# Rotary rotation by SBUF copies instead of float32 matmuls, first loads in another order, scores matmuls of a pair as one step: two layers of a hybrid conv/attention backbone

### What is the reference?

```
def rope_axis(xh, pos):
    # rotate-half rotary on xh (B, L, Hx, d) with integer positions pos (L,)
    ...
    x1, x2 = jnp.split(xh.astype(jnp.float32), 2, axis=-1)
    return jnp.concatenate([x1 * cos - x2 * sin, x2 * cos + x1 * sin], axis=-1)

def rope_2d(x, row, col):
    half = HEAD_DIM // 2
    y = jnp.concatenate([rope_axis(x[..., :half], row), rope_axis(x[..., half:], col)], axis=-1)
...
    u_lat = modulate_norm(h_lat, norm_mix_pre[i], s1l, sc1l)
    if i % N_MIXERS == 0:
        y_lat = short_conv_mixer(u_lat, conv_w_in[j], conv_k[j], conv_w_out[j])
    else:
        q_l, k_l, v_l = qkv_heads(u_lat, attn_w_qkv[j], attn_q_gain[j], attn_k_gain[j])
        q_l = rope_2d(q_l, row, col)
        k_l = rope_2d(k_l, row, col)
        k_all = jnp.concatenate([cache_k[:, j].astype(k_l.dtype), k_l], axis=1)
        v_all = jnp.concatenate([cache_v[:, j].astype(v_l.dtype), v_l], axis=1)
        y_lat = block_attention(q_l, k_all, v_all) @ attn_w_o[j]
    h_lat = gated_residual(h_lat, y_lat, norm_mix_post[i], g1l)
    u_lat = modulate_norm(h_lat, norm_ffn_pre[i], s2l, sc2l)
    f_lat = conv_ffn(u_lat, ffn_w_up[i], ffn_conv[i], ffn_w_down[i])
    h_lat = gated_residual(h_lat, f_lat, norm_ffn_post[i], g2l)
```

### What was edited?

1. Rotary: with `ROPE = "dma"` the matmul with `rrot` goes. Each normalised half head in `Y` is copied to a tile `Z` by four transfers on the SP queue, each 32 partitions of 512 float32 (64 KB), which swap neighbouring groups of 32 partitions. The sine table carries the sign. The sine product reads `Z` in SBUF instead of PSUM. `Z` is from the pool `FB` for half 0 and `TM` for half 1, of two slots each. The load of `rrot` goes.
2. First loads: only half 0 of the first unit's input is issued on the SP queue at the start; the first convolution weights and then half 1 are issued on the GpSimd queue behind the modulation weights, ahead of the first norm.
3. Attention: the two scores matmuls of a pair of chunks are one step of the scheduler instead of two.

The rest of the diff moves the sum of squares into `ones_sum`, which with these flags issues the same matmul as before; `STAT`, `STATN`, `SPLIT` and `SPLIT2` keep the old behaviour.

```diff
@@ -36,6 +36,12 @@
 MUL = "pool"
 SHARE = "PDPDPDPDEE"
 COS = "pool"
+START2 = True
+ROPE = "dma"
+STAT = "pe"
+STATN = "pe"
+SPLIT = False
+SPLIT2 = False
 LATE = 60
 EARLY = 40
 
@@ -462,13 +468,13 @@
-        def load_x(ui, after=(), cts=(0, 1)):
+        def load_x(ui, after=(), cts=(0, 1), q="sp"):
             for ct in cts:
                 for kc in range(KC):
                     c0 = ui * 1024 + ct * 512
-                    P.dma("sp", h[:, kc, c0:c0 + 512], x_in[:, kc, c0:c0 + 512], 262144,
+                    P.dma(q, h[:, kc, c0:c0 + 512], x_in[:, kc, c0:c0 + 512], 262144,
                           reads=list(after), writes=[("h", kc, 2 * ui + ct)])
-        load_x(0)
+        load_x(0, cts=(0,) if START2 else (0, 1))
@@ -563,7 +569,21 @@
                 return [("ra", 2 * (8 + kc) + ct) for kc in range(KC)]
             return [("u", kc, ct) for kc in range(KC)]
 
-        def norm_gen(U, l, ai, bpart, alt=False, first=False, split=False):
+        def ones_sum(s, k, ss, rs, by):
+            if by == "pe":
+                P.op("pe", lambda e: e.matmul(psv(ss), ones, sqv(s), start=(k == 0), stop=(k == KC - 1)),
...
@@ -741,10 +761,10 @@
                      reads=[t, rk, qk], writes=[rk], cost=0.25)
             return t, r, rk
 
-        def conv_in_gen(U, alt):
+        def conv_in_gen(U, alt, pre={}):
             ck = lambda j, i: par[:, P_CK + j * 8 + i:P_CK + j * 8 + i + 1]
             for i in range(8):
-                wt = load_w(win[i], KC * 384)
+                wt = pre[i] if i in pre else load_w(win[i], KC * 384)
                 csb = Tile(EV, 2)
                 rc = Tile(EV, 2)
                 Tc = Tile(PA, 2)
@@ -908,11 +928,21 @@
                 P.op("act", lambda e: e.activation(out=dst, in_=evv(Y), func=AF.Copy), reads=[Y], writes=dk, cost=c_act(512))
                 P.dma("sp", so, lambda: evv(Y), 262144, reads=[Y], is_output=True)
                 return
-            P.op("pe", lambda e: e.matmul(psv(b), rrot_t[:], evv(Y), start=True, stop=True), reads=[Y, "rrot"], writes=[b], cost=c_mm(1, 512, 4))
+            if ROPE == "dma":
+                Z = Tile((FB, TM)[ct], 1)
+                zv = lambda: fbv(Z)
+                zk = [("z", id(Z), i) for i in range(4)]
+                for i in range(4):
+                    d0 = 32 * (i ^ 1)
+                    P.dma("sp", lambda d0=d0: zv()[d0:d0 + 32, :], lambda i=i: evv(Y)[32 * i:32 * i + 32, :], 65536, reads=[Y, Z], writes=[zk[i]])
+            else:
+                zv = lambda: psv(b)
+                zk = []
+                P.op("pe", lambda e: e.matmul(psv(b), rrot_t[:], evv(Y), start=True, stop=True), reads=[Y, "rrot"], writes=[b], cost=c_mm(1, 512, 4))
             P.op(COS, lambda e: e.tensor_tensor(out=evv(X), in0=evv(Y), in1=tab[:, 0, ct * 512:(ct + 1) * 512], op=ALU.mult),
                  reads=[Y] + TK, writes=[X], cost=c_dve(512) if COS == "dve" else c_pool(512))
-            P.op("dve", lambda e: e.tensor_tensor(out=evv(Y), in0=psv(b), in1=tab[:, 1, ct * 512:(ct + 1) * 512], op=ALU.mult),
-                 reads=[b] + TK, writes=[Y], cost=c_dve(512))
+            P.op("dve", lambda e: e.tensor_tensor(out=evv(Y), in0=zv(), in1=tab[:, 1, ct * 512:(ct + 1) * 512], op=ALU.mult),
+                 reads=[Z] + zk + TK if zk else [b] + TK, writes=[Y], cost=c_dve(512))
             P.op("dve", lambda e: e.tensor_tensor(out=dst, in0=evv(Y), in1=evv(X), op=ALU.add), reads=[Y, X], writes=dk, cost=c_dve(512))
 
         def v_gen(U):
@@ -972,11 +1002,12 @@
                     two = keys[2 * pi:2 * pi + 2]
                     sb_ = Tile(PA, 2)
                     pt = Tile(EV, 1)
-                    for x, (k0, vch) in enumerate(two):
-                        o = P.op("pe", lambda e, sb_=sb_, k0=k0, v3=v3, j=j, q_ap=q_ap, x=x: e.matmul(
-                            v3(psv(sb_, x * 512)), kt[:, j, k0:k0 + 128], q_ap, start=True, stop=True),
-                            reads=KK(j, k0, 128) + qk, writes=[sb_], cost=c_mm(1, 512))
-                        o.prio -= EARLY
+                    def sc(e, sb_=sb_, two=two, v3=v3, j=j, q_ap=q_ap):
+                        for x, (k0, vch) in enumerate(two):
+                            ins = e.matmul(v3(psv(sb_, x * 512)), kt[:, j, k0:k0 + 128], q_ap, start=True, stop=True)
+                        return ins
+                    o = P.op("pe", sc, reads=[k for k0, _ in two for k in KK(j, k0, 128)] + qk, writes=[sb_], cost=c_mm(2, 512))
+                    o.prio -= EARLY
                     ptv = lambda lo=0, n=1024, pt=pt: evv(pt, 0, 512).bitcast(BF16)[:, lo:lo + n]
                     P.op("act", lambda e, sb_=sb_, ptv=ptv: e.activation(out=ptv(), in_=psv(sb_, 0, 1024), func=AF.Exp, scale=att_scale),
                          reads=[sb_], writes=[pt], cost=c_act(1024), table="le")
@@ -1046,6 +1077,10 @@
             return proj_post_gen(U, 1, 1, KC, lambda m: wo[m], rhs_a, AK, ypos=YP[("wo", U.name)])
 
         run(mod_gen(0, [1, 0], homes=[0, 2, 4, 6, 16, 18, 20]))
+        pre = {}
+        if START2:
+            pre[0] = load_w(win[0], KC * 384)
+            load_x(0, cts=(1,), q="pool")
         run(norm_gen(S0, 0, 0, 0, alt=True, first=True))
         HM = [16, 18, 20, 16]
 
@@ -1057,17 +1092,17 @@
                     P.dma("sp", h[:, kc, c0:c0 + 512], x_in[:, kc, c0:c0 + 512], 262144,
                           reads=[("ra", 2 * i)], writes=[("h", kc, 2 * ui + ct)])
                 yield
-            if ui == 1:
+            if ui == 1 and ROPE != "dma":
                 P.dma("sp", rrot_t[:], rrot, 65536, writes=["rrot"])
 
-        run(weave(loading(conv_in_gen(S0, True), 1), chain(norm_gen(S1, 0, 0, 0), mod_gen(0, [2], HM)), 3.3))
+        run(weave(loading(conv_in_gen(S0, True, pre), 1), chain(norm_gen(S1, 0, 0, 0), mod_gen(0, [2], HM)), 3.3))
         run(conv_out_gen(S0))
         run(weave(loading(conv_in_gen(S1, False), 2), chain(norm_gen(PU, 0, 0, 0, alt=True), mod_gen(0, [3], HM)), 3.3))
@@ -1128,6 +1163,10 @@
         ang = (pos * inv[d % 32]).astype(np.float32)
         cos[d] = np.cos(ang)
         sin[d] = np.sin(ang)
+    if ROPE == "dma":
+        for d in range(128):
+            if d % 64 < 32:
+                sin[d] = -sin[d]
     shared["rope"] = f(np.stack([cos, sin]))
     R = np.zeros((128, 128), np.float32)
     for d in range(128):
```

More of the change, by code:

```diff
@@ L381, in build_program @@
     rope = din("rope", [2, 128, TS])
-    rrot = din("rrot", [128, 128])
+    rrot = din("rrot", [128, 128]) if ROPE != "dma" else None
     h_out = dout("h_out", [128, KC, TT])
@@ L403, in build_program @@
         ones32_t = sb("ones32", 128, F32)
-        rrot_t = sb("rrotsb", 128, F32)
+        rrot_t = sb("rrotsb", 128, F32) if ROPE != "dma" else None
         silu_t = sb("silu", 16, BF16)
@@ L564, in UK, with norm_gen @@
             return [("u", kc, ct) for kc in range(KC)]
-        def norm_gen(U, l, ai, bpart, alt=False, first=False, split=False):
+        def ones_sum(s, k, ss, rs, by):
+            if by == "pe":
+                P.op("pe", lambda e: e.matmul(psv(ss), ones, sqv(s), start=(k == 0), stop=(k == KC - 1)),
+                     reads=[s, "ones"], writes=[ss], cost=c_mm(1, 512))
+                return
+            cost = c_pool(512) if by == "pool" else c_dve(512)
+            if k == 0:
+                P.op(by, lambda e: e.tensor_copy(out=psv(ss), in_=sqv(s)), reads=[s], writes=[ss], cost=cost)
+            elif k < KC - 1:
+                P.op(by, lambda e: e.tensor_tensor(out=psv(ss), in0=psv(ss), in1=sqv(s), op=ALU.add), reads=[s, ss], writes=[ss], cost=cost)
+            else:
+                P.op(by, lambda e: e.tensor_tensor(out=fbv(rs), in0=psv(ss), in1=sqv(s), op=ALU.add), reads=[s, ss], writes=[rs], cost=cost)
+                P.op("pe", lambda e: e.matmul(psv(ss), ones32_t[:], fbv(rs), start=True, stop=True), reads=[rs, "ones32"], writes=[ss], cost=c_mm(1, 512, 4))
+        def norm_gen(U, l, ai, bpart, alt=False, first=False, split=False, by="pe"):
             mv, cf = mvs[l], cfs[l]
@@ L577, in norm_gen @@
                          reads=[("h", kc, ht)], writes=[s], cost=c_act(512))
-                    P.op("pe", lambda e, s=s, kc=kc, ss=ss: e.matmul(psv(ss), ones, sqv(s), start=(kc == 0), stop=(kc == KC - 1)),
-                         reads=[s, "ones"], writes=[ss], cost=c_mm(1, 512))
+                    if kc == KC - 1:
+                        rs = Tile(FB, 1)
+                    ones_sum(s, kc, ss, rs if kc == KC - 1 else None, by)
                     if kc % 2:
                         yield
-                rs = Tile(FB, 1)
                 rstd(ss, rs, fbv, 512, D)
@@ L607, in proj_post_gen, with rstd_and_add @@
             kept = {}
-            def rstd_and_add(ct, ss, ys):
+            def rstd_and_add(ct, ss, ys, rs):
                 hc0 = U.h0 + ct * 512
                 n = 511 if (U is S0 and fix is None and ct == 1) else 512
-                rs = Tile(FB, 1)
                 rstd(ss, rs, fbv, 512, D)
```

(18 more changed lines are left out.)

### What does the profiler show before the change?

The page is one execution under the profiler, slowest core; times in us unless marked ns, Lnnn a source line. Parts: engine busy times, 40 slices in busy tenths (PEclk is TensorE's granted clock), DMA queues, the critical chain, the costliest instruction groups (busy, mean ns, idle before and its releaser), DMA issues.

```text
span 2682.9 us, 36036 instructions; the slowest of 8 cores (2667.8 to 2682.9 us)
## 1 busy us (share of the span) xinstructions
PE 2496.4 (93%) x12244; PEld 1105.1 (41%) x12244; DVE 1728.6 (64%) x2084; ACT 1380.5 (51%) x1976; POOL 837.7 (31%) x783
## 2 busy tenths in 40 slices
PE   2999999999999999999899889998999999999997
PEld 1444444444444444444333333343444434444443
DVE  2657576773767287456878777865787547736743
ACT  3343436542454244346788668878854335424432
POOL 1000002441343144223676156730033214413420
PEclk9999999999999999999999999999999999999999
DMA  8767555447765766681010100123244764496457
GB/s 170 148 98 142 82 84 91 78 73 135 124 111 105 131 119 122 109 144 27 16 32 5 28 1 5 28 40 72 40 71 70 126 127 78 73 168 146 79 97 155
DMA packets 72164, 238.05 MB, mean 89 GB/s; under 512 B 7984, under 2 KB 9520, under 8 KB 71984
## 3 DMA queue, kind: packets, MB, share of 16 engines
q0 software_dynamic: 55280, 205.02, 45.3%
q1 hardware_dynamic: 16704, 30.72, 3.6%
HBM read 426.03 MB, written 14.68 MB: 164 GB/s over the span
## 4 chain that ended last, share of the span: by engine, by line
PE 75%; DVE 7%; ACT 6%; issue 6%; DMA 6%; SPq 0%; POOL 0%; ACTq 0%; DVEq 0%; POOLq 0%
PE ps L724 35%; PE ps L655 20%; PE ps L976 4%; ACT ev L981 4%; PE ps L986 4%; DVE ev L816 4%; PE ps L891 4%; DMA wsl<-wdn 3%; DMA h<-x_in 2%; PE ps L688 1%; PE ps L1001 1%; PE ps L911 1%; PE ps L578 1%; PE ps L1033 1%; PE ps L927 1%
## 5 line engine op out<-in xcount | busy, mean ns | idle before, releaser
L724 PE MATMUL ps<-u,wsl 128*128 128x512 bf16 x4608 | 1021.9, 380 | 22.4 <-DVE ev L816 20.7
L816 DVE SCALAR_TENSOR_TENSOR ev<-ps,par,ev 128x1023 f32<-128x1023 f32 (+1 forms) x528 | 664.9, 1278 | 210.2 <-ACT zb L810 120.4
L655 PE MATMUL ps<-ra,wsl 128*128 128x512 bf16 x2880 | 663.3, 382 | 19.8 <-DMA wsl<-wdn 15.7
L724 PEld LDWEIGHTS ps<-u,wsl 128*128 128x128 bf16 x4608 | 445.0, 98 | 568.8 <-issue 48.9
L806 ACT ACTIVATE ev<-ps,par 128x1024 f32<-128x1024 f32 x264 | 293.7, 1113 | 294.5 <-PE ps L724 290.9
L821 POOL TENSOR_TENSOR ra<-ev 128x1024 bf16<-128x1024 f32 x132 | 315.1, 2387 | 407.2 <-DVE ev L816 295.0
L655 PEld LDWEIGHTS ps<-ra,wsl 128*128 128x128 bf16 x2880 | 280.1, 98 | 363.2 <-issue 40.6
L981 ACT ACTIVATE ev<-ps 128x1024 bf16<-128x1024 f32 x336 | 333.3, 1023 | 78.1 <-PE ps L976 76.1
L976 PE MATMUL ps<-ra 128*128 128x512 bf16 x672 | 239.1, 379 | 37.9 <-ACT ev L981 37.1
L1011 POOL TENSOR_TENSOR ev<-ev 128x512 f32<-128x512 f32 x192 | 222.7, 1160 | 80.8 <-ACT ev L981 54.6
L819 ACT ACTIVATE ev<-ev 128x1024 f32<-128x1024 f32 x132 | 139.5, 1057 | 186.2 <-DVE ev L816 185.1
(11 more groups left out here) (104 smaller groups left out, 2188.8 us busy)
## 6 DMA issues: line engine op xcount, KB each, us to landing
wsl<-wup POOLq DMA_DIRECT2D x132, 512.0 KB, 5.7
wsl<-wdn POOLq DMA_DIRECT2D x96, 704.0 KB, 7.7
wsl<-win POOLq DMA_DIRECT2D x24, 768.0 KB, 8.6
wsl<-modw POOLq DMA_DIRECT2D x29, 512.0 KB, 6.6
h<-x_in SPq DMA_DIRECT2D x48, 256.0 KB, 10.2
h_out<-h SPq DMA_DIRECT2D x48, 256.0 KB, 10.5
ra<-modw POOLq DMA_DIRECT2D x19, 512.0 KB, 12.4
wsl<-wqk POOLq DMA_DIRECT2D x30, 256.0 KB, 5.6
```

Source lines behind the costliest of these rows:

```text
L655: ins = e.matmul(psv(b), w3[:, k, :], rhs_fn(k, ct), start=(k == 0), stop=(k == nk - 1))
L724: ins = e.matmul(psv(T, ct * 512, 512), w3[:, kc, lo:lo + 128], ud[:, kc, ct * 512:(ct + 1) * 512], start=(kc == 0), stop=(kc == KC - 1))
L816: return e.scalar_tensor_tensor(out=dst, in0=src, scalar=fck(j, s, c), in1=dst, op0=ALU.mult, op1=ALU.add)
```

### How long did it take before?

| | |
|---|---|
| time before, median of 3 (lowest, highest) | 2684.84 us (2683.01, 2790.98) |
| profiled execution, its time / span of its slowest core | 2684.05 / 2682.9 us |
| spans of the 8 cores | 2667.8 to 2682.9 us |
| granted TensorE clock, mean over the span | 0.988 to 0.992 |
| TensorE (PE) busy | 2496.4 us, 93% |
| VectorE (DVE) busy | 1728.6 us, 64% |
| ScalarE (ACT) busy | 1380.5 us, 51% |
| GpSimd (POOL) busy | 837.7 us, 31% |
| chain that ended last | PE 75%, DVE 7%, ACT 6%, issue 6%, DMA 6% |

### What did the forecast say?

TensorE was taken to set the pace nearly everywhere, VectorE in S0's query stage once the matmuls go, and transfers at the start. Rotary 19 + start 5 + pairing 3 = 27 us, so 2657 us, range 2636 to 2685.

### What happened to the run time?

The kernel needs nearly the same time, 0.33% less.

Over nine runs each, taken together on one chip, the changed kernel took 2681.07 us (median) beside 2686.51 us before; the ratio is 0.9967, 95% interval 0.9955 to 0.998: 9 us faster, where 28 were forecast. The time of 2681.07 lies in the stated range, but the effect is a third of what was forecast.

A forecast was written before the change was run, and what follows sets the result against it.

The forecast's parts named there:

- the gain of the rotary: Rotary stages: removing 34 us of TensorE matmuls brings back about 19 us, with VectorE becoming the limit in S0's query stage.
- the price of pairing: Attention stages: keeping the two scores matmuls together changes no work; 3 us counted over the stages, uncertain in sign.
- The copies take nothing from VectorE: S0's query stage: copies leave VectorE's work unchanged, so it becomes the limit; 4 to 6 of 14 us come back.
- A copy takes some 3 us, which the buffers hide: Rotary copies, 160 of 64 KB: some 3 us each, hidden by two buffers per copy pool and eight for evacuated tiles.
- this way to lose time: Rotary: late copies hold VectorE before each sine product, 40 stalls of 0.8 us net, 2709 us; slower by over 2%: 0.05.
- The start is bound by transfers, 5 us of 9 come back: Start: DMA 0.89 busy; two 768 KB weight loads move behind the first norm's loads, 9 us, of which 5 counted.

### Why was the prediction wrong?

Forecast were 28 us (2657; 27 by the sum of its terms); 9 were measured (ratio 0.9967, interval 0.9955 to 0.998). The 9 us are the difference of two large effects. Making the two scores matmuls of a pair one step gains 43 us: done alone, it gave a ratio of 0.9842 to the kernel before (interval 0.9818 to 0.9865). Replacing the float32 rotary matmuls by copies costs about 30 us: with the matmuls put back in the changed kernel its ratio to before is 0.9857 instead of 0.9967, and the copies alone give 1.0099, 27 us slower. The new first loads gain nothing measurable. The steps of the prediction that failed are the gain of the rotary (19 us forecast, about 30 lost) and the price of pairing (3 us forecast, 43 gained).

1. *TensorE sets the pace in the rotary stages, so of the 34 us of matmuls that go some 19 come back.* TensorE did set the pace, and the 34 us went; the step from there to a gain failed. A kernel with neither matmul nor copy, which leaves the swap of rows out of the computation, took 0.986 of before, where the one with the matmuls took 0.9857. VectorE takes over: it was busy 10.00 of 10 us in the dense part of S1's stage, where TensorE had 9.52 and then 7.95. The prediction took VectorE's load to stay as it was (57.32 of 65 us in S0's query stage, 53 of 75 in S1's). In the dense part of S1's stage of the kernel before, too, VectorE still had room:

```profile
1240.00:1250.00 10.00, 10.00 (x38) 4.44 (x37) 8.56 (x13) 6.21 (x11) 5.51 (x5) 1.00 0.00 0
1250.00:1260.00 10.00, 10.00 (x42) 4.33 (x41) 8.08 (x12) 6.18 (x11) 4.10 (x5) 1.00 0.00 0
```

Without the matmuls it did 13 instructions in 10 us, as many as with them, and was full, since they took longer.
2. *The copies take nothing from VectorE.* The missing PSUM operand does: the sine product now reads two SBUF tiles, and where GpSimd runs beside it 0.68 us become up to 1.75. Without a swap that product and the sum behind it took 77.8 us where they had taken 57.4 with the matmul. These 20 us are as much as the 19 us that were forecast. That they are the reason why nothing came back is an inference from the full VectorE: no kernel was run in which the swap costs nothing and the product still reads PSUM. In the changed kernel itself the two took 63.6 us, 6 us more.
3. *A copy takes some 3 us, which the buffers hide.* A copy landed in 2.0 us, so the term was even generous for one; what was left out is that a half head needs four, issued one behind the other at 0.575 us (median). So the swapped half head is there about 3.8 us after its first issue (three issues and a landing), and the buffers did not hide it: VectorE stood 31.3 us before the sine product for the copies over the whole run, and issues and landings led the chain of waits in S1's stage with 63%. One copy of the same bytes in place of four (which leaves the swap out) took 0.9874 of before, so about 25 of the 30 us hang on the number of issues. The prediction named this way to lose time, VectorE standing before each sine product, but as a late landing and as the lesser chance.
4. *The fixed order.* The schedule was made with 0.06 us for an issue. With 0.6 us, and nothing else changed, 16 us came back (0.9907), about half of the loss. So about half of it goes with an order made for issues of no length; that the rest is the length of the issues themselves is argued, not measured apart. The two overlap: with a quarter of the issues the old estimate is also nearer the truth.
5. *The clock.* In the rotary stretches the granted clock was 0.82 and 0.81 of full speed, where it had been 0.91 and 0.92; between the levels 1.2 and 2.4 GHz that is a larger share of the time at the lower one. In these stretches TensorE was also busy for less time, 55.9 of 75 and 43.7 of 65 us instead of 65.4 and 58.1. What part of the loss is due to it was not separated from the waits that bring it about.
6. *Pairing changes no work, 3 us, uncertain in sign.* The mechanism was overlooked and the term is 43 us. In the attention stages TensorE idled 20 and ScalarE 50 of 230 us, neither full: a sign that each waits for the other in turn, not that nothing can be had. It was there to be read: TensorE waited 0.35 us every 2.3 us for an exponential to free the buffer of the next pair, put the first half there, did a values product, and only then the second half, for which the next exponential waited. With the halves together and nothing else changed, the time from the first to the last exponential fell from 203.2 to 184.2 us in S1's attention and from 199.6 to 178.9 in S0's.
7. *The start is bound by transfers, 5 us of 9 come back.* The first convolution matmul did start 11 us earlier (51.6 instead of 62.5 us, mean over the cores), but it needs both halves of the input soon after, TensorE stood another 8.66 us, and the convolution's 112th weight load started 2 us later than before (91.1 instead of 88.9). Pairing with the new first loads (0.9857) and without (0.9842) take the same time within the noise.

That the change came out faster, and its time inside the range, was luck: two terms were of the wrong size, 19 forecast where -30 was measured and 3 where 43 was, and the errors nearly cancel.

### What carries over to other kernels?

Before work is taken off the fullest engine, look at the next fullest in the dense part of the stage, slice by slice, and at where its operands come to lie afterwards. Count transfers that a later instruction waits for by the issue times of all of them in a row plus the landing of the last, and give the scheduler that number; the landing time of one says too little. Where two engines both idle a little at full clock in a steady loop, look whether the fills of a buffer that one hands to the other are placed apart in the order: placing both together was worth 1.6% here.

### What did the runs show of the hardware that was not expected?

- A 64 KB copy of 32 partitions holds the SP queue 0.575 us, one of 256 KB and 128 partitions 0.465 us: four times the data for less time. They land in 2.0 and 2.3 us (medians).
- A VectorE product of two SBUF operands (128x512 float32) takes 0.68 us alone and up to 1.75 us beside a GpSimd product, which itself goes from 1.27 to 1.57 us in the median; with one operand in PSUM it stayed at 0.67 to 0.69 us in all 40 instances beside the same GpSimd work.
